# The small levels of a triangular inverse: T's blocks from a third group of products and a second masked copy

## The edit

At each of the four later levels a third group of 32 products computes the update's transpose, U^T Z, into the second half of the same PSUM bank, behind the group of Z^T U and ahead of the one semaphore that ends both. VectorE puts it into T's blocks with a second masked copy, under a mask of the lower pieces, and no longer transposes U at these levels; the wait between the two VectorE instructions is gone. The first level keeps its transposition. The byte constants grow by 160 columns for the new mask.

```diff
+    u["lowc"] = np.concatenate([(r // (2 * s) == q // (2 * s)) & (r % (2 * s) >= s) & (q % (2 * s) < s)
+                                for s in LEVELS[:5]], 1)
...
+        def dt_blocks():
+            return PS[:, 0, H * Q:2 * H * Q].rearrange("p (h t) -> p h t", h=H)
+
...
                 for h in range(H):
                     for b in range(B):
                         x = mm(blocks(0)[quad(b), h], zc[quad(b), h], uc[quad(b), h], start=True, stop=True)
+                for h in range(H):
+                    for b in range(B):
+                        x = mm(dt_blocks()[quad(b), h], uc[quad(b), h], zc[quad(b), h], start=True, stop=True)
                 x.then_inc(du_mm.sem, 1)
...
                 v.tensor_copy(uc[:], over_heads(c("ident32"))).then_inc(uc_set.sem, 1)
                 uc_set.wait(dve, k)
                 btc_ready.wait(dve, k)
-                put(k, 0, btc[:])
-
-            def put(k, l, src):
-                v.copy_predicated(uc[:], over_heads(c("upc")[:, l * Q:(l + 1) * Q]), src).then_inc(u_put.sem, 1)
-                u_put.wait(dve, k, l + 1)
+                v.copy_predicated(uc[:], over_heads(c("upc")[:, 0:Q]), btc[:]).then_inc(u_put.sem, 1)
+                u_put.wait(dve, k, 1)
                 v.transpose(tc[:].rearrange("p h t -> p (h t)"), uc[:].rearrange("p h t -> p (h t)")).then_inc(t_ready.sem, 1)
 
             def put_level(k, l):
                 du_mm.wait(dve, k, l)
-                put(k, l, blocks(0))
+                t_ready.wait(dve, k, l)
+                v.copy_predicated(uc[:], over_heads(c("upc")[:, l * Q:(l + 1) * Q]), blocks(0)).then_inc(u_put.sem, 1)
+                v.copy_predicated(tc[:], over_heads(c("lowc")[:, l * Q:(l + 1) * Q]), dt_blocks()).then_inc(t_ready.sem, 1)
...
-        e.const = lambda k: (e.cu if k in ("up", "upc") else e.cf)[:, where[k][0]:where[k][1]]
+        e.const = lambda k: (e.cu if k in ("up", "upc", "lowc") else e.cf)[:, where[k][0]:where[k][1]]
```

## What the kernel has to compute

```python
        kb = kc * bc[..., None]
        a = jnp.where(strict, jnp.einsum('bhid,bhjd->bhij', kb, kc) * decay, 0.0)
        rhs = jnp.concatenate([vc * bc[..., None], kb * jnp.exp(gcum)[..., None]], axis=-1)
        sol = lax.linalg.triangular_solve(eye + a, rhs, left_side=True, lower=True)
        ...
        v_new = u - jnp.einsum('bhcd,bhde->bhce', wk, s)
        o = (jnp.einsum('bhcd,bhde->bhce', qc * jnp.exp(gcum)[..., None], s)
             + jnp.einsum('bhij,bhje->bhie', jnp.einsum('bhid,bhjd->bhij', qc, kc) * decay, v_new))
        s = (s * jnp.exp(glast)[..., None]
             + jnp.einsum('bhcd,bhce->bhde', kc * jnp.exp(glast - gcum)[..., None], v_new))
```

## Where the time went without the edit

| | |
|---|---|
| time, median of 3 | 4074.82 us (4066.22 to 4080.45) |
| the profiled execution: time, span | 4077.51 us, 4075.9 us |
| TensorE matmuls busy over the span | 3386.8 us (83%) |
| VectorE, ScalarE, GpSimd busy over the span | 1262.4 (31%), 711.4 (17%), 1092.9 us (27%) |
| stretch 585 to 1110 us, in which this stage lies: TensorE, VectorE, ScalarE, GpSimd busy | 430.9, 253.0, 125.7, 157.8 us of 525 |
| granted TensorE clock in that stretch, over the whole span | 0.77, 0.893 of full speed |

### One profiled run, no edit

One profiled execution on the slowest core, in us unless ns is written; L12 is line 12 of the kernel. 1 busy time (PEld: TensorE's weight loads), 2 busy tenths in 40 slices (PEclk: granted clock), 3 DMA queues, 4 the chain that ended last, 5 costly groups with the idle time before them and its releaser, 6 DMA issues. The chain is left out here.

```text
span 4075.9 us, 63461 instructions
## 1 busy us (share of the span) xinstructions
PE 3386.8 (83%) x26694; PEld 3136.0 (77%) x26694; DVE 1262.4 (31%) x1573; ACT 711.4 (17%) x1205; POOL 1092.9 (27%) x672
## 2 busy tenths in 40 slices
PE   1889968888717289999999399889986799999995
PEld 1877847676617289999999399656676799999994
DVE  4570023555460312222222400035543132222224
ACT  3220122222210100000000200046631100000001
POOL 2434122333112132223222232301122423222220
PEclk6999967877858699999999699889998899999997
DMA  2223110101032220111110022355620211111101
GB/s 110 73 61 119 49 53 33 38 21 37 22 107 87 93 73 31 51 41 36 51 36 21 16 88 93 114 156 156 182 64 10 68 36 36 54 33 51 41 21 47
DMA packets 267300, 255.76 MB, mean 63 GB/s; under 512 B 23496, under 2 KB 228897, under 8 KB 267000
## 3 DMA queue, kind: packets, MB, share of 16 engines
q1 hardware_dynamic: 259704, 225.88, 17.3%
q0 software_dynamic: 7424, 27.40, 2.2%
HBM read 196.49 MB, written 58.85 MB: 63 GB/s over the span
## 5 line engine op out<-in xcount | busy, mean ns | idle before, releaser
L331 PE MATMUL PS<-hT_high,w_gu_split 128*128 128x384 f32 x4224 | 851.9, 335 | 92.6 <-POOL w_gu_split L413 92.6
L331 PEld LDWEIGHTS PS<-hT_high,w_gu_split 128*128 128x128 f32 x4224 | 745.0, 188 | 94.3 <-POOL w_gu_split L413 94.3
L331 PE MATMUL PS<-ffn_act_split,w_down_split 128*128 128x384 f32 x3168 | 557.3, 336 | 8.3 <-issue 8.3
L331 PEld LDWEIGHTS PS<-ffn_act_split,w_down_split 128*128 128x128 f32 x3168 | 553.8, 189 | 8.9 <-issue 8.9
L331 PE MATMUL PS<-hT_low,w_gu_split 128*128 128x384 f32 x2112 | 480.5, 335 | 0.0
L331 PEld LDWEIGHTS PS<-hT_low,w_gu_split 128*128 128x128 f32 x2112 | 377.6, 188 | 0.0
L498 DVE TENSOR_TENSOR ffn_act<-ffn_act,PS 128x1152 f32<-128x1152 f32 x44 | 59.6, 1354 | 960.8 <-PE PS L331 960.8
L492 DVE TENSOR_TENSOR xT<-xT,PS 128x1152 f32<-128x1152 f32 x176 | 238.3, 1354 | 316.6 <-PE PS L331 316.6
L410 POOL CAST w_gu_split<-w_gu_raw 128x1024 fp32r<-128x1024 f32 x88 | 91.4, 1039 | 673.4 <-PE PS L331 645.3
L479 ACT CAST ffn_act_split<-ffn_act 128x1152 fp32r<-128x1152 f32 x44 | 51.2, 1163 | 1003.7 <-PE PS L331 698.9
L413 POOL TENSOR_TENSOR w_gu_split<-w_gu_raw,w_gu_split 128x1024 fp32r<-128x1024 f32 x88 | 210.7, 2395 | 16.2 <-POOL w_gu_split L410 16.2
(11 more groups left out here) (340 smaller groups left out, 4911.9 us busy)
## 6 DMA issues: line engine op xcount, KB each, us to landing
w_gu_raw<-in_ffn_w_gu_dram SPq DMA_DIRECT2D x88, 512.0 KB, 3.9
w_down_raw<-in_ffn_w_down_dram SPq DMA_DIRECT2D x22, 1024.0 KB, 5.9
cache_k<-in_cache_c_k_dram SPq DMA_DIRECT2D x64, 256.0 KB, 5.1
cache_v<-in_cache_c_v_dram SPq DMA_DIRECT2D x64, 256.0 KB, 4.9
xT_dram<-xT SPq DMA_DIRECT2D x2, 4608.0 KB, 12.9
rest_dram<-rest_rows SPq DMA_DIRECT2D x36, 256.0 KB, 2.1
xT<-xT_dram SPq DMA_DIRECT2D x2, 4608.0 KB
qk_dram<-qk_cols SPq DMA_DIRECT2D x16, 576.0 KB, 2.8
```

The source lines that it names most:

```text
L331: m = nc.tensor.matmul(PS[:, banks + j, 0:GN], wl if p == 2 else wh, sl if p == 1 else sh, start=(n == 0 and p == 0), stop=(n == last and ...
```

## Measured

The edit cost 0.77% of the run time.

The changed kernel takes 4105.95 us (median of 5, 4097.01 to 4113.63) against 4074.82 us before (median of 5 as well): a ratio of 1.0077 with a 95% interval from 1.0048 to 1.0106, that is 31 us more (20 to 43). The profiled execution took 4105.21 us, its span is 4103.6 us, 27.7 us over the span before.

What follows compares the result with a forecast made beforehand. TensorE and VectorE paths were both taken as full at three later levels: 3 x 0.64 us x 9 turns = 17.3 us, less 1, plus 1, about 17 us, 4074.8 to 4092 us; 8 in 10 between 4078 and 4103.

Steps and rivals of the forecast that it cites:

- The step that failed: In the gated-delta levels, the added group was priced at its duration: 0.64 us, 3 levels, 9 turns, 17.3 us.
- The duration of the group on the path: At the second to fourth levels, the added group fills TensorE for 0.64 us and delays VectorE by as much.
- VectorE's part: At each level a masked copy replaces the transposition, both 0.45 us; the 0.04 us wait goes, about 1 us over 36 levels.
- The first level: At the first merging level, 3.3 us of slack while VectorE is in other work hide the added group.
- The way to the other side: Later in each turn, TensorE's waits for VectorE take up most of the shift: 4080 us, not slower; the same 0.31, faster 0.06.
- The clock: In the gated-delta levels, added groups running at the lower clock were to add 1 us.

## Review

### Why the prediction was right in direction and too small

The forecast was slower, 4092 us with 4078 to 4103 as its range; measured were 4105.95 us, ratio 1.0077 (1.0048 to 1.0106). The direction was right; the time lies above the range.

- **The main cause of the measured loss.** The third group adds TensorE time on the path, an estimated 14 us (27 levels of the 0.51 us that it takes in one), and, as much again, makes TensorE run out of instructions. Standing ahead of every 256th instruction cost TensorE 23.0 us in the changed kernel's stage and 0.4 us before; 16.6 of the 23.0 us lay in the steps between the levels' merges. With two wide products a level (8 instructions) that nobody reads put into the kernel before, it took 12 us more (2 to 22), and with them twice 40 us (28 to 53). With the third group's own 32 small products (128 instructions), unread, it took 28 us more (18 to 37), and with them twice 79 us (67 to 91), though a small group holds TensorE for no longer (0.53 us against 0.76 for the wide pair). So some 10 to 16 us of the loss is the number of instructions (10 between the medians of those two kernels, 4095.1 and 4084.65 us; 16 as 28 less 12, with an uncertainty nearly as large). In the doubled kernels, one step between two merges at the full clock took 7.18 us with the small products and 5.89 with the wide ones, with TensorE busy for 5.85 and 5.76 us: the rest is standing still.
- **The step that failed.** The forecast priced a group of 32 small products at its duration, 0.64 us at each of three levels in nine turns, 17.3 us, and put the supply of TensorE's instructions at nothing. It took the added group to run at the speed of the groups already there. Those ran inside a stretch of 69 TensorE instructions a us; with the third group the same stretch asks for 88 a us, and instruction packets of 256 came no faster than one in 3.4 us, 75 a us. The trace before had what a check needed: a small float32 product is four instructions (two weight loads, two products: 32 products stand as x64 of each), and the 69 instruction packets of the stage, 3.4 us apart at the closest, can be seen in its DMA queue of instructions.
- **Instruction blocks.** Packets of 16,384 bytes and stops 256 instructions apart are one thing. The Trainium skill, page "Runtime: NRT & Kernel Launch", section "Instruction fetch mechanics", says that an engine's instruction memory is refilled in 16 KiB blocks of 256 instructions while the current block runs; the trace agrees (256 between stops, 16,384 bytes a packet). The Trainium skill calls the cost of such a boundary, in the same section, "mostly hidden": so it is before (0.4 us over 68 boundaries), and not after (23.0 us over 86), where the measurement decides.
- **The duration of the group on the path.** Where no stop came in between and the clock was full, the step from one merge to the next took 4.91 us instead of 4.40: 0.51 us for the added group, not 0.64, as its loads overlap those of the group ahead (1.21 us for both, 0.68 for one). This term was too large: at 0.51 us, 27 levels come to an estimated 14 us. VectorE's part was taken for a gain of 0.04 us a level from the wait that goes. Two masked copies without a wait between them start 0.35 us apart and overlap, while the transposition started 0.49 us behind its copy, so T was ready 0.16 us sooner after the first copy. But the next Z started only 0.02 us sooner (0.97 us behind the first copy against 0.99), as TensorE was in other products until then.
- **The first level.** That the group is hidden there held: it ended at 859.79 us and VectorE was in other work until 862.55.
- **The way to the other side.** The rival outcome, in which TensorE's waits for VectorE later in the turn take up most of the shift, did not come: in the trace the first tile's first merge comes 0.4 us later than before, the last tile's last one 24.7 us later.
- **The clock.** One us was added for groups at the lower clock; no run shows that size. The granted clock over the stage was 0.77 before and 0.78 after, but its place moves between executions: one turn's levels took 24.55 us at 0.58 before and 20.80 us at 1.00 after. The two traces alone can't split the loss to the microsecond. In four steps between merges at the full clock the stops of the changed kernel delayed the next merge by as much as they lasted (6.90 us with 1.97 us of stops against 4.91 without); for the steps at the lower clock and for the stops outside the levels, how much lies on the path stays open.

### What to carry to other kernels

Price an added group on TensorE by its number of instructions as well as by its time: divide the instructions of the stretch it joins by the stretch's length, and compare with the rate at which instruction packets arrive (here 256 in 3.4 us at best). Where unrolled code is made of products of 32x32, as here, it can be limited by that supply, and here a transposition on another engine, one instruction of 0.45 us, was cheaper than 32 products of 0.51 us in all and 128 instructions. A pause marked "issue" inside a group of like instructions, at places a multiple of 256 instructions apart, is the sign.

### What the runs showed of the hardware that was not expected

- TensorE took up to 128 loads and products of 32x32 in 0.64 us, 200 instructions a us, but in no run did two packets of 256 start less than 3.3 us apart (3.4 in the changed kernel). After every 256th instruction the next packet started about 1.1 us later (median in the changed kernel); most packets took 0.9 to 1.4 us, and where TensorE was waiting (stops of over 0.6 us) it went on 1.2 to 1.6 us after the packet's end.
- These stops ahead of every 256th instruction appear in the profile as "issue" on whatever instruction comes first in the new block, transpositions of another stage of work among them, and so spread over many lines in the list of waits.
- With the 32 small products a level added twice to the kernel before, it lost 79 us, where once cost 28. One step at the full clock shows why: 7.18 us with both groups against 4.40 with none, so two groups of 0.51 us cost 2.78 us, 1.7 us of it stops.
